# Value product of two attention branches turned round: values stationary, transposed probabilities streaming, two heads in two column halves

## Chip, cores and metric

One core of one Trainium2 chip runs the whole program in one launch. The metric is the device time in microseconds (us) of one execution. Engines are called PE (TensorE), DVE (VectorE), ACT (ScalarE), POOL (GpSimd) and SP (SyncE, which issues the transfers).

## What is computed

One step of a two-layer encoder trunk. 1024 prompt tokens and 64 sample tokens (with 1024 cached keys) pass through an input projection, three parallel branches and an output projection. Branch A is a gated recurrence, branch B attends to the 256 keys chosen by an indexer, branch C is differential attention with two softmax maps per head. B and C have 4 heads of width 64 each. What matters here, cut from the reference:

```
s = einsum('bqhd,bqkhd->bqhk', q, k_sel) * (64 ** -0.5)          # B, kept keys only
p = softmax(s);  o_b = einsum('bqhk,bqkhd->bqhd', p, v_sel)
attn = p0 - lam * p1                                             # C, two maps
o_c = rmsnorm(einsum('bhqk,bkhe->bqhe', attn, v), subln) * (1 - lam_init)
x = x + rmsnorm(concat([y_a, o_b * silu(b_g), o_c * silu(c_g)]) @ w_out)
```

All matrix products around the change are float32.

## The kernel before

The program loops twice (one pass for each layer) over one block in which each engine has its own instruction stream; semaphores tie them together. A layer has a front part (norm, projections, indexer, recurrence, the top-k search on DVE) and the attention part, lines 1213 to 1317 on PE, on which the change works.

**Units.** The attention part runs over 72 units: 9 query tiles in the order 2, 8 (the 64 sample rows), 3, 0, 1, 4, 5, 6, 7, and in each tile four C heads and then four B heads (h = 0 to 3). Prompt tile t attends to t+1 key tiles of 128 keys, the sample tile to 8 cached ones and one of 64. Unit i goes through these steps:
- `qk`: scores into PSUM (PE, L1245, mask L1248 or L1251; two maps for C, one for B), row maximum (DVE, L1057), exponential with row sums (ACT, L818).
- combine (DVE, L422 to L434): reciprocal of the sum; for C also e0 + cf * e1.
- `tr`: PE transposes the probabilities (L1264) in groups of up to four key tiles into the one transpose bank, `tbank`. One copy (L411, ACT for C, DVE for B) takes each group to `pT` in SBUF; only then may the next group be written. Tiles 0 to 3 have one group, 4 to 7 two, the sample tile three.
- `pv`: the value product (L1281). For each key tile the transposed probabilities (128 x 128) are loaded as stationary operand and the 64 value columns of the head stream past; the sum over key tiles builds up in `obank` as 128 queries x 64.
- divide (DVE, L448): `obank` times the reciprocal of the sum, into `yt`; for C also the sum of squares (L452). POOL multiplies by the gates (L639 to L651).
- `ytr`: four transposes of `yt` (L1291) and a copy (ACT, L831), once for each tile; then four `proj` steps (L1313), one for each quarter of the output projection, then square (ACT, L841) and rows (DVE, L1078).

**Order.** `schedule()` (L80) writes the order of the steps by hand, and every engine walks the same list. Step i of its loop issues `qk` of unit i+1, one `proj` quarter if one is waiting, `tr` of unit i, and `pv` of unit i-1: between the first and the second group of `tr` if there are two or three groups, else ahead of the second map of `qk`. A float32 product is recorded as two passes, each with its own weight load; a float32 transpose as one.

```
k0, k1 = 4 * g, min(4 * g + 4, w // P)
ins = copy(pT[i % 2][:, k0:k1, 0:r], src[:, 0:k1 - k0, 0:r])
```

Of the kernel before, what the change touches and what calls it, by code (L numbers as in the profile page):

```python
# [76 lines left out]
YTR = 2  # L77


def schedule():  # L80
# [18 lines left out]
    for i, (t, kind, h) in enumerate(units):  # L99
# [8 lines left out]
        pv = [("pv", i - 1)] if i else []  # L108
# [9 lines left out]
        steps += groups[1:]  # L118
# [3 lines left out]
    steps.append(("pv", len(units) - 1))  # L122
    steps += [("rows", n) for n in finish]
# [29 lines left out]
TJOB = {k: n for n, k in enumerate([s for s in STEPS if s[0] in ("tr", "ytr")])}  # L153
# [6 lines left out]
def build(nc, x0, w_in, acst, gate_w, npost, w_out, ckT, kidxT, vcache,  # L160
# [7 lines left out]
    with ctx:  # L168
# [100 lines left out]
        rden = sm[:, 160:164]  # L269
# [9 lines left out]
        sub2 = sb("sub2", DC)  # L279

# [3 lines left out]
        obank = ps[:, 7 * BANK:7 * BANK + DC]  # L284
# [115 lines left out]
        def evac_pT(eng, copy, i, g):  # L400
# [4 lines left out]
            if i >= 2 and g == 0:  # L405
                eng.wait_ge(o_filled, i - 1)
# [3 lines left out]
            if k1 > k0:  # L410
                ins = copy(pT[i % 2][:, k0:k1, 0:r], src[:, 0:k1 - k0, 0:r])  # L411
            if w % P and k1 < 4 * g + 4 and k1 == w // P:
                ins = copy(pT[i % 2][0:w % P, k1, 0:r], src[0:w % P, k1 - k0, 0:r])
            ins.then_inc(t_drained, 1)

        def combine(dve, link, i, f):
# [8 lines left out]
            rr = [rden[0:r, 2 * (i % 2) + m:2 * (i % 2) + m + 1] for m in range(2)]  # L425
# [10 lines left out]
        def divide(dve, i, link):  # L436
# [4 lines left out]
            dve.wait_ge(o_filled, i + 1)  # L441
            if n >= 2 and kind == "C" and h == 0:
                dve.wait_ge(t_filled, TJOB[("ytr", n - 2)] + 1)
            if kind == "C" and h == 0 and n >= 1:
                dve.wait_ge(y_ready, 2 * n - 1)
            col = (BW if kind == "C" else 0) + DC * h
            yy = yt[n % 2][0:r, col:col + DC]
            vec.tensor_scalar(yy, obank[0:r, :], rden[0:r, 2 * (i % 2):2 * (i % 2) + 1], None,  # L448
                              ALU.mult).then_inc(o_drained, 1)
            dve.wait_ge(o_drained, i + 1)  # L450
            if kind == "C":
                vec.scalar_tensor_tensor(ysq[0:r, :], yy, 1.0 / DC, yy, ALU.mult, ALU.mult,  # L452
# [955 lines left out]
```

## Time and profile before

| what | value |
|---|---|
| median of 3 runs | 2077.38 us (2076.96 to 2079.85) |
| profiled execution, span | 2076.9 us |
| PE busy / weight loads / DVE / ACT / POOL | 90% / 55% / 59% / 26% / 15% |
| mean granted TensorE clock | 0.931 |
| attention part of the first layer | 597 to 1042 us |
| attention part of the second layer | 1630 to 2076 us |

No time of its own beyond the span is recorded for the profiled execution; its span lies 0.5 us under the median of the runs. A row of the profile names engine, line, operation, output and inputs; "128*64" is the part of the array, rows times columns, that an instruction covers.

### The profile page before, as it was taken

The page shows a single profiled execution, that of the slowest core. Times are in us where ns is not written, and L with a number is a line of the kernel's source. Part 1 is how long each engine was busy: PE and PEld are TensorE (multiplying, and loading weights), DVE is VectorE, ACT ScalarE, POOL GpSimd, SP SyncE. Part 2 cuts the span into 40 slices and gives each one's busy share as a digit, 9 for nine tenths or more (in the row PEclk, how much of TensorE's full clock was granted, in tenths as well). Part 3 has the DMA queues.
Part 4 walks back from the last instruction along what each step waited for, and adds up shares of the span by engine and source line. Part 5 has one row for each costly group of instructions (what it writes and reads, how often), then busy time and mean ns, then how long its engine had stood idle before and what let it go on. Part 6 is the DMA issues. An engine that isn't in the chain of part 4 may idle for free. (4 is left out here: it accounts for less than half of the span.)

```text
span 2076.9 us, 21666 instructions
## 1 busy us (share of the span) xinstructions
PE 1871.0 (90%) x7650; PEld 1139.7 (55%) x7650; DVE 1235.4 (59%) x2634; ACT 538.1 (26%) x940; POOL 311.5 (15%) x389
## 2 busy tenths in 40 slices
PE   2999998999988999999839999989999888899997
PEld 2445454558864545666424455535588545566663
DVE  3158997099975445555240699961999644455551
ACT  2054005100023223333020631141010232333330
POOL 1000005040011123110120000052200111221111
PEclk8966999999989999999959679999999999999999
DMA  7000100101040211000150001101100402010000
GB/s 237 24 23 1 41 21 21 41 21 41 21 177 1 82 31 41 21 21 1 41 166 23 21 1 41 41 0 41 41 21 21 178 1 97 16 41 21 21 21 31
DMA packets 21476, 90.79 MB, mean 44 GB/s; under 512 B 4656, under 2 KB 9264, under 8 KB 16368
## 3 DMA queue, kind: packets, MB, share of 16 engines
q1 hardware_dynamic: 21376, 89.44, 12.5%
q8 instruction: 64, 1.05, 0.2%
q14 instruction: 36, 0.29, 0.0%
HBM read 71.30 MB, written 22.59 MB: 45 GB/s over the span
## 5 line engine op out<-in xcount | busy, mean ns | idle before, releaser
L1114 PE MATMUL ps<-r_xn,r_w 128*128 128x512 f32 (+1 forms) x1824 | 604.8, 495 | 9.0 <-ACT r_vg L774 6.5
L1114 PEld LDWEIGHTS ps<-r_xn,r_w 128*128 128x128 f32 x1824 | 304.7, 194 | 309.1 <-issue 306.9
L953 DVE TENSOR_SCALAR_CACHE_REDUCE r_ix<-r_sc,smi 128x384 bf16<-128x384 f32 x434 | 405.3, 999 | 2.2
L1057 DVE TENSOR_REDUCE sm<-ps 128x1 f32<-128x384 f32 (+8 forms) x216 | 174.7, 813 | 175.1 <-PE ps L1251 88.3
L818 ACT ACTIVATE r_sc<-ps,sm 128x384 f32<-128x384 f32 (+8 forms) x216 | 170.3, 789 | 365.9 <-DVE sm L1057 365.1
L1206 PE MATMUL ps<-r_w,r_xn 128*128 128x256 f32 (+1 forms) x1152 | 251.4, 380 | 0.0
L1206 PEld LDWEIGHTS ps<-r_w,r_xn 128*128 128x128 f32 (+1 forms) x1152 | 210.8, 184 | 39.8 <-issue 5.0
L1281 PE MATMUL ps<-r_vg,r_w 128*128 128x64 f32 (+1 forms) x1184 | 154.8, 275 | 20.7 <-DVE r_w L448 11.1
L1245 PE MATMUL ps<-r_qk,r_ix 128*128 128x128 f32 (+4 forms) x608 | 159.2, 395 | 15.7 <-POOL r_ix L602 11.9
L1281 PEld LDWEIGHTS ps<-r_vg,r_w 128*128 128x128 f32 (+1 forms) x1184 | 143.6, 192 | 38.5 <-DVE r_w L411 21.4
L1264 PE MATMUL ps<-ident,r_sc 128*128 128x128 f32 (+1 forms) x720 | 116.9, 271 | 35.3 <-ACT r_w L411 17.1
L1245 PEld LDWEIGHTS ps<-r_qk,r_ix 128*128 128x128 f32 (+1 forms) x608 | 105.3, 200 | 72.9 <-issue 54.6
L1313 PE MATMUL ps<-r_xn,r_ag 128*128 128x512 f32 (+1 forms) x288 | 135.2, 613 | 6.1 <-DVE r_res L1078 6.1
L1313 PE MATMUL ps<-r_xn,r_ax 128*128 128x512 f32 (+1 forms) x288 | 130.7, 596 | 0.0
L448 DVE TENSOR_SCALAR r_w<-ps,sm 128x64 f32<-128x64 f32 (+1 forms) x144 | 40.1, 279 | 150.9 <-PE ps L1281 149.6
L1264 PEld LDWEIGHTS ps<-ident,r_sc 128*128 128x128 f32 (+1 forms) x720 | 81.7, 145 | 83.4 <-issue 35.1
L939 DVE SCALAR_TENSOR_TENSOR r_sc<-r_vg,sm,r_sc 128x384 f32<-128x384 f32 (+6 forms) x98 | 98.7, 1008 | 24.5 <-ACT r_vg L753 16.5
L1098 PE MATMUL ps<-ident,r_vg 128*128 128x128 f32 (+1 forms) x144 | 30.6, 392 | 73.3 <-DVE r_vg L872 73.3
L1012 DVE TENSOR_TENSOR_SCAN r_vg<-r_ax,r_vg 128x1024 f32<-128x1024 f32 x8 | 27.4, 3428 | 110.0 <-POOL r_vg L578 110.0
L1178 PE MATMUL ps<-iks,iqs 128*128 128x384 f32 (+4 forms) x176 | 84.0, 590 | 8.3 <-ACT r_vg L753 6.0
L753 ACT ACTIVATE r_vg<-ps 128x384 f32<-128x384 f32 (+6 forms) x112 | 83.7, 760 | 26.6 <-PE ps L1178 18.7
L1313 PEld LDWEIGHTS ps<-r_xn,r_ag 128*128 128x128 f32 (+1 forms) x288 | 52.0, 190 | 64.7 <-issue 57.9
(173 smaller groups left out, 1833.7 us busy)
## 6 DMA issues: line engine op xcount, KB each, us to landing
r_w<-w_in SPq DMA_DIRECT2D x28, 1024.0 KB, 4.8
r_vg<-y SPq DMA_DIRECT2D x16, 512.0 KB, 3.9
xres<-y SPq DMA_DIRECT2D x16, 512.0 KB, 4.2
r_xn<-w_out SPq DMA_DIRECT2D x2, 4096.0 KB, 12.2
y<-r_res SPq DMA_DIRECT2D x16, 512.0 KB, 2.9
o_k<-r_qk SPq DMA_DIRECT2D x4, 1088.0 KB, 16.3
y<-x SPq DMA_DIRECT2D x8, 512.0 KB, 8.2
r_xn<-ckT SPq DMA_DIRECT2D x2, 2048.0 KB, 7.5
```

The lines of the kernel that those rows point to most:

```text
L753: ins = nc.scalar.activation(dst, src, ACT.Relu, scale=scale)
L818: ins = nc.scalar.activation(ex[2 * (i % 2) + m][0:r, 0:w], on_slot(s, w, r), ACT.Exp, bias=negm[0:r, c:c + 1], accum_out=den[0:r, c:c + 1])
L939: ins = vec.scalar_tensor_tensor(sc[t][0:r, :], src, iw[0:r, t, h:h + 1], sc[t][0:r, :], ALU.mult, ALU.add)
L953: ins = vec.tensor_scalar(unsel[t][0:rows(t), :], sc[t][0:rows(t), :], b, None, ALU.is_ge, ALU.add, accum_out=cnt[0:rows(t), c:c + 1])
L1057: vec.tensor_reduce(negm[0:r, c:c + 1], on_slot(s, w, r), X, ALU.max, negate=True)\
L1114: ins = nc.tensor.matmul(on_slot(key)[:, c0:c0 + cn], w[:, k, P * s:P * (s + 1)], xnT[:, k, c0:c0 + cn], start=(k == 0), stop=(k == KT - 1))
L1178: ins = nc.tensor.matmul(on_slot(key)[:, o:o + kn], q, keys, start=True, stop=True)
L1206: ins = nc.tensor.matmul(on_slot(key)[0:rows(t), BW * (t - t0):BW * (t - t0 + 1)], xnT[:, k, P * t:P * t + rows(t)], w[:, k, :], start=(k ...
L1245: ins = nc.tensor.matmul(out, q, keys, start=True, stop=not (diag or masked is not None))
L1264: ins = nc.tensor.transpose(tbank[0:kn, P * (k - 4 * g):P * (k - 4 * g) + r], ex[2 * (i % 2)][0:r, P * k:P * k + kn], ident[0:r, 0:r])
L1281: ins = nc.tensor.matmul(obank[0:r, :], pT[i % 2][0:kn, k, 0:r], vals, start=(k == 0), stop=(k == nk - 1))
L1313: ins = nc.tensor.matmul(mixb[0:r, part // 2, :], yk[:, P * t:P * t + r], wo[:, k, c0:c0 + BANK], start=(k == 0), stop=(k == KT - 1))
```

## The change

The stationary and the streaming operand of `pv` change places, and `pv` handles two heads. For each key tile the 64 value columns of head h-1 are loaded into the left 64 columns of the array and those of head h into the right 64; the transposed probabilities of either head (128 keys x 128 queries) stream. `obank` then holds, for the two heads one above the other, value columns x queries. A new step `ot` brings that back: ACT copies `obank` to the new tile `yTc`, PE transposes it (one 128 x 128 transpose, new line 1303) into `tbank`, and DVE divides from there, two heads in one step.

In `schedule()`, `pv` is issued in even steps only (for units i-2 and i-1), at the place it had. Odd steps have no `pv`; `ot` of the pair comes at their end, behind the last group of `tr`. `ytr` moves from step 2 to step 4 of a tile.

```
-YTR = 2
+YTR = 4
...
-        pv = [("pv", i - 1)] if i else []
+        pv = [("pv", i - 1)] if i and i % 2 == 0 else []
+        back = [("ot", i - 2)] if i >= 3 and i % 2 else []
...
-        steps += groups[1:]
+        steps += groups[1:] + back
...
-    steps.append(("pv", len(units) - 1))
-    steps += [("rows", n) for n in finish]
+    steps += [("pv", len(units) - 1)] + [("rows", n) for n in finish] + [("ot", len(units) - 1)]
...
-TJOB = {k: n for n, k in enumerate([s for s in STEPS if s[0] in ("tr", "ytr")])}
+TJOB = {k: n for n, k in enumerate([s for s in STEPS if s[0] in ("tr", "ytr", "ot")])}
...
-        pT = [r_w[:, b * NT * P:(b + 1) * NT * P].rearrange("p (k n) -> p k n", k=NT) for b in range(2)]
+        pTf = [r_w[:, b * PAST:(b + 1) * PAST] for b in range(3)]
...
-            dve.wait_ge(o_filled, i + 1)
+            dve.wait_ge(t_filled, TJOB[("ot", i)] + 1)
...
-            vec.tensor_scalar(yy, obank[0:r, :], rden[0:r, 2 * (i % 2):2 * (i % 2) + 1], None,
-                              ALU.mult).then_inc(o_drained, 1)
+            for j in range(2):
+                q = 2 * ((i - 1 + j) % 8)
+                ins = vec.tensor_scalar(yt[n % 2][0:r, col + DC * j:col + DC * (j + 1)], tbank[0:r, DC * j:DC * (j + 1)],
+                                        rden[0:r, q:q + 1], None, ALU.mult)
+            ins.then_inc(t_drained, 1)
...
+                        elif s[0] == "pv":
+                            r = rows(ATT[s[1]][0])
+                            act.wait_ge(o_filled, s[1] // 2 + 1)
+                            if s[1] >= 3:
+                                act.wait_ge(t_filled, TJOB[("ot", s[1] - 2)] + 1)
+                            nc.scalar.copy(yTc[:, 0:r], obank[:, 0:r]).then_inc(o_drained, 1)
...
                             for k in range(nk):
-                                if t < SAMPLE:
-                                    c = {"B": 0, "C": 2}[kind] * BW + DB * h
-                                    vals, kn = vg[:, k, c:c + DB], P
-                                else:
-                                    vals, kn = sample_v(k, kind, h)
-                                ins = nc.tensor.matmul(obank[0:r, :], pT[i % 2][0:kn, k, 0:r], vals,
-                                                       start=(k == 0), stop=(k == nk - 1))
+                                for j in range(2):
+                                    if t < SAMPLE:
+                                        c = {"B": 0, "C": 2}[kind] * BW + DB * (h - 1 + j)
+                                        vals, kn = vg[:, k, c:c + DB], P
+                                    else:
+                                        vals, kn = sample_v(k, kind, h - 1 + j)
+                                    ins = nc.tensor.matmul(obank[DB * j:DB * (j + 1), 0:r], vals,
+                                                           pTf[(i - 1 + j) % 3][0:kn, r * k:r * (k + 1)],
+                                                           start=(k == 0), stop=(k == nk - 1))
                             ins.then_inc(o_filled, 1)
+                        elif s[0] == "ot":
+                            r = rows(ATT[s[1]][0])
+                            pe.wait_ge(t_drained, TJOB[s])
+                            pe.wait_ge(o_drained, s[1] // 2 + 1)
+                            nc.tensor.transpose(tbank[0:r, 0:P], yTc[:, 0:r], ident[:, :]).then_inc(t_filled, 1)
```

Room moves too: the probabilities have three buffers in place of two, the reciprocals eight, the squares of the projection go to a corner of another region, and `ysq` and `yTc` are new tiles.

The order on PE at C heads 1 and 2 of query tile 5 (units 49 and 50; L1264 is `tr`, L1281 `pv`, L1245 and L1251 `qk`, L1313 `proj`), before:

```order
L1264 MATMUL ps<-ident,r_sc 128x128 x4
L1281 MATMUL ps<-r_vg,r_w 128x64 x6
L1264 MATMUL ps<-ident,r_sc 128x128 x2
L1245 MATMUL ps<-r_qk,r_ix 128x512
L1245 MATMUL ps<-r_qk,r_ix 128x128 x2
L1251 MATMUL ps<-chunk,diagm 128x128
L1245 MATMUL ps<-r_qk,r_ix 128x512
L1245 MATMUL ps<-r_qk,r_ix 128x128 x2
L1251 MATMUL ps<-chunk,diagm 128x128
L1313 MATMUL ps<-r_xn,r_ag 128x512 x4
L1264 MATMUL ps<-ident,r_sc 128x128 x4
L1281 MATMUL ps<-r_vg,r_w 128x64 x6
```

and in the changed kernel (L1277 is `tr`, L1295 `pv`, L1303 `ot`, L1258 and L1264 `qk`, L1333 `proj`):

```order
L1277 MATMUL ps<-ident,r_sc 128x128 x6
L1303 MATMUL ps<-ident,yTc 128x128
L1258 MATMUL ps<-r_qk,r_ix 128x512
L1258 MATMUL ps<-r_qk,r_ix 128x128 x2
L1264 MATMUL ps<-chunk,diagm 128x128
L1258 MATMUL ps<-r_qk,r_ix 128x512
L1258 MATMUL ps<-r_qk,r_ix 128x128 x2
L1264 MATMUL ps<-chunk,diagm 128x128
L1333 MATMUL ps<-r_xn,r_ag 128x512 x4
L1277 MATMUL ps<-ident,r_sc 128x128 x4
L1295 MATMUL ps<-r_w,r_vg 64x128 x12
L1277 MATMUL ps<-ident,r_sc 128x128 x2
```

In the odd step the two groups of `tr`, 4 and 2 transposes, now stand side by side with `ot` behind them; the even step has 12 products where it had 6.

On DVE at B heads 1 and 2 of the same tile (units 53 and 54; L1057 is the maximum, L411 the copy out of `tbank`, L448 the divide, L427 the reciprocal), before:

```order
L1057 TENSOR_REDUCE sm<-ps 128x1
L411 COPY r_w<-ps 128x512
L448 TENSOR_SCALAR r_w<-ps,sm 128x64
L411 COPY r_w<-ps 128x256
L427 RECIPROCAL sm<-sm 128x1
L1057 TENSOR_REDUCE sm<-ps 128x1
L411 COPY r_w<-ps 128x512
L448 TENSOR_SCALAR r_w<-ps,sm 128x64
L411 COPY r_w<-ps 128x256
```

and in the changed kernel (L1072, L413, L451, L429 in the same roles, L458 the squares):

```order
L1072 TENSOR_REDUCE sm<-ps 128x1
L413 COPY r_w<-ps 128x512
L413 COPY r_w<-ps 128x256
L451 TENSOR_SCALAR r_w<-ps,sm 128x64 x2
L458 SCALAR_TENSOR_TENSOR ysq,sm<-r_w 128x64 x2
L429 RECIPROCAL sm<-sm 128x1
L1072 TENSOR_REDUCE sm<-ps 128x1
L413 COPY r_w<-ps 128x512
L413 COPY r_w<-ps 128x256
```

The divide moved from between the two copies of every step to behind both copies of the odd one.

## Rows read from the trace of the kernel before

**Rows 1.** The page: busy time of the engines; granted clock in 40 slices.
```profile
PE 1871.0 (90%) x7650; PEld 1139.7 (55%) x7650; DVE 1235.4 (59%) x2634; ACT 538.1 (26%) x940; POOL 311.5 (15%) x389
...
PEclk8966999999989999999959679999999999999999
```
**Rows 2.** The page, costliest groups: busy, mean ns, idle before and releaser.
```profile
L1281 PE MATMUL ps<-r_vg,r_w 128*128 128x64 f32 (+1 forms) x1184 | 154.8, 275 | 20.7 <-DVE r_w L448 11.1
```
**Rows 3.** Timeline, tile 5, C head 1: start us, duration us, engine, line, operation.
```profile
849.10 0.60 PE L1264 MATMUL ps<-ident,r_sc 128*128 128x128 f32 x4
...
849.53 1.45 PE L1281 MATMUL ps<-r_vg,r_w 128*128 128x64 f32 x12
849.73 0.59 ACT L411 COPY r_w<-ps 128x512 f32<-128x512 f32 x1 [1.94 <-PE ps L1264]
...
850.82 0.39 PE L1264 MATMUL ps<-ident,r_sc 128*128 128x128 f32 x2
...
851.24 0.37 ACT L411 COPY r_w<-ps 128x256 f32<-128x256 f32 x1 [0.92 <-PE ps L1264]
```
**Rows 4.** Timeline, tile 5, C head 3: square of the projection ahead of the copy.
```profile
865.43 0.60 PE L1264 MATMUL ps<-ident,r_sc 128*128 128x128 f32 x4
...
865.63 1.02 ACT L841 ACTIVATE r_w<-ps 128x1024 bf16<-128x1024 f32 x1 [1.45 <-PE ps L1313]
...
866.64 0.58 ACT L411 COPY r_w<-ps 128x512 f32<-128x512 f32 x1
...
867.27 0.44 PE L1264 MATMUL ps<-ident,r_sc 128*128 128x128 f32 x2
```
**Rows 5.** Timeline, tile 5, B head 1: copy by DVE.
```profile
874.59 0.63 PE L1264 MATMUL ps<-ident,r_sc 128*128 128x128 f32 x4 [0.36 <-DVE sm L427]
...
875.25 0.69 DVE L411 COPY r_w<-ps 128x512 f32<-128x512 f32 x1
...
876.34 0.39 PE L1264 MATMUL ps<-ident,r_sc 128*128 128x128 f32 x2
```
**Rows 6.** Timeline, tile 5, B head 3: copy behind two maxima of the next tile.
```profile
883.46 0.61 PE L1264 MATMUL ps<-ident,r_sc 128*128 128x128 f32 x4
...
884.67 0.68 DVE L411 COPY r_w<-ps 128x512 f32<-128x512 f32 x1
...
885.40 0.44 PE L1264 MATMUL ps<-ident,r_sc 128*128 128x128 f32 x2
```
**Rows 7.** Groups by shape, first layer's attention: copies of one and three key tiles.
```profile
L411 ACT COPY r_w<-ps 128x384 f32<-128x384 f32 x8 | 3.8, 474 | 4.2 <-PE ps L1264 4.2
...
L411 ACT COPY r_w<-ps 128x128 f32<-128x128 f32 x8 | 2.1, 265 | 10.9 <-PE ps L1264 10.9
```
**Rows 8.** Timeline of PE, sample tile.
```profile
646.09 0.46 PE L1264 MATMUL ps<-ident,r_sc 64*128 64x64 f32 x4 [1.20 <-ACT r_w L411]
647.01 0.24 PE L1264 MATMUL ps<-ident,r_sc 64*64 64x64 f32 x1 [0.46 <-ACT r_w L411]
...
660.44 1.15 PE L1281 MATMUL ps<-r_xn,r_w 128*64 128x64 f32 x16
```
**Rows 9.** Timeline of PE, where array shapes 128*128 and 128*64 follow each other.
```profile
621.66 0.50 PE L1264 MATMUL ps<-ident,r_sc 128*128 128x128 f32 x3
622.09 1.93 PE L1245 MATMUL ps<-r_xn,r_ix 128*64 128x512 f32 x4
623.86 0.28 PE L1245 MATMUL ps<-r_qk,r_ix 128*64 128x64 f32 x2
624.06 0.88 PE L1281 MATMUL ps<-r_vg,r_w 128*128 128x64 f32 x6
```
**Rows 10.** Windows: stretch, length, busy of PE, PEld, DVE, ACT, POOL, clock, DMA, GB/s.
```profile
635.00:640.00 5.00, 3.99 (x9) 1.60 (x10) 1.82 (x4) 1.08 (x5) 0.01 (x1) 0.50 0.00 0
...
750.00:755.00 5.00, 2.76 (x21) 2.06 (x19) 3.92 (x15) 0.92 (x4) 2.63 (x5) 0.94 0.00 0
755.00:760.00 5.00, 5.00 (x24) 3.96 (x24) 2.79 (x11) 2.04 (x8) 4.57 (x6) 0.72 0.10 24
```

More of the change, by code:

```diff
@@ L248, in build @@
         ring = [r_w[:, b * KT * UW:(b + 1) * KT * UW].rearrange("p (k n) -> p k n", k=KT) for b in range(RING)]
-        pT = [r_w[:, b * NT * P:(b + 1) * NT * P].rearrange("p (k n) -> p k n", k=NT) for b in range(2)]
-        yt = [r_w[:, 2 * NT * P + b * 512:2 * NT * P + (b + 1) * 512] for b in range(2)]
-        ysq = r_w[:, 2 * NT * P + 1024:2 * NT * P + 1024 + DC]
-        mixsq = r_w[:, :].bitcast(bf16)[:, 2 * (2 * NT * P + 1024 + DC):2 * (2 * NT * P + 1024 + DC) + DM]
+        pTf = [r_w[:, b * PAST:(b + 1) * PAST] for b in range(3)]
+        yt = [r_w[:, 3 * PAST + b * 512:3 * PAST + (b + 1) * 512] for b in range(2)]
+        mixsq = r_xn[:, :].bitcast(bf16)[:, 2 * KT * DM:2 * KT * DM + DM]
         mixsq2 = mixsq.rearrange("p (s b) -> p s b", s=2)
@@ L279, in build @@
         sub2 = sb("sub2", DC)
+        ysq = sb("ysq", DC)
+        yTc = sb("yTc", P)
         ps = ctx.enter_context(nc.psum_tensor("ps", [P, 8 * BANK], f32))
@@ L404, in evac_pT @@
             eng.wait_ge(t_filled, TJOB[("tr", i, g)] + 1)
-            if i >= 2 and g == 0:
-                eng.wait_ge(o_filled, i - 1)
+            if i >= 3 and g == 0:
+                eng.wait_ge(o_filled, (i - 3) // 2 + 1)
             k0, k1 = 4 * g, min(4 * g + 4, w // P)
@@ L410, in evac_pT @@
             if k1 > k0:
-                ins = copy(pT[i % 2][:, k0:k1, 0:r], src[:, 0:k1 - k0, 0:r])
+                dst = pTf[i % 3][:, r * k0:r * k1].rearrange("p (k n) -> p k n", k=k1 - k0)
+                ins = copy(dst, src[:, 0:k1 - k0, 0:r])
             if w % P and k1 < 4 * g + 4 and k1 == w // P:
-                ins = copy(pT[i % 2][0:w % P, k1, 0:r], src[0:w % P, k1 - k0, 0:r])
+                ins = copy(pTf[i % 3][0:w % P, r * k1:r * (k1 + 1)], src[0:w % P, k1 - k0, 0:r])
             ins.then_inc(t_drained, 1)
@@ L424, in combine @@
             d = [den[0:r, (f + m) % 4:(f + m) % 4 + 1] for m in range(2)]
-            rr = [rden[0:r, 2 * (i % 2) + m:2 * (i % 2) + m + 1] for m in range(2)]
+            rr = [rden[0:r, 2 * (i % 8) + m:2 * (i % 8) + m + 1] for m in range(2)]
             if kind == "B":
@@ L440, in divide @@
             vec = nc.vector
[L441 to L442 removed]
+            dve.wait_ge(t_filled, TJOB[("ot", i)] + 1)
+            if n >= 2 and kind == "C" and h == 1:
                 dve.wait_ge(t_filled, TJOB[("ytr", n - 2)] + 1)
[L444 removed]
+            if kind == "C" and h == 1 and n >= 1:
                 dve.wait_ge(y_ready, 2 * n - 1)
[L446 to L453 removed]
+            col = (BW if kind == "C" else 0) + DC * (h - 1)
+            for j in range(2):
[3 more added lines that the diff above has]
+            ins.then_inc(t_drained, 1)
+            dve.wait_ge(t_drained, TJOB[("ot", i)] + 1)
+            if kind == "C":
+                for j in range(2):
+                    yy = yt[n % 2][0:r, col + DC * j:col + DC * (j + 1)]
+                    ins = vec.scalar_tensor_tensor(ysq[0:r, :], yy, 1.0 / DC, yy, ALU.mult, ALU.mult,
+                                                   accum_out=msc[0:r, h - 1 + j:h + j])
+                    if j == 0:
+                        link(ins)
+                ins.then_inc(yh_ready, 1)
         with nc.Fori(0, DEPTH) as layer:
@@ L525, in _ @@
                     finish(0)
-                    sp.wait_ge(o_filled, last + 1)
+                    sp.wait_ge(o_filled, last // 2 + 1)
                     sp.dma_start(wo, w_out[layer]).then_inc(wo_in, 16)
@@ L1065, in _ @@
                                 evac_pT(dve, vec.tensor_copy, i, g)
-                            if g == 0 and i >= 1:
-                                divide(dve, i - 1, link)
-                        elif s[0] == "pv" and s[1] == len(ATT) - 1:
+                        elif s[0] == "ot":
                             divide(dve, s[1], link)
```

17 lines of the change are left out of this document (9 added, 8 removed).

## Prediction

> **What bounds the kernel now.** I read the page first. PE is busy 90% of the span, DVE 59%, ACT 26% [rows 1]: a saving counts if it is PE's, and a wait counts if PE stands in it. Then the costliest groups: the value product is 1440 recorded passes in both layers, 1184 of them in this row and 256 for the cached values, and PE idles only 20.7 us ahead of the 1184 [rows 2]. The overlapping durations there say nothing of throughput, so I went to the timeline. At tile 5, C head 1, twelve passes take 1.45 us [rows 3]. The last lasts about 0.27 us, so the step from pass to pass is (1.45 - 0.27) / 11 = 0.107 us. In this stretch PE goes from `tr` to `pv` to `tr` to `qk` with no gap: PE's issue order is the critical path. The copy of the first group runs from 849.73 to 850.32 while `pv` is issued from 849.53 to 850.82 [rows 3]. So `pv` has two roles: it costs 1.29 us and it covers a wait.
>
> **Step 1, cheaper passes.** The pass count stays 1440: two heads, each with its own values and probabilities, for every key tile. What changes is the shape: 64 columns to load, 128 to stream, and two heads in separate halves of the array. No row shows two halves at work. The nearest rows on either side: the sample tile loads 64 columns and streams 64, sixteen passes in 1.15 us, (1.15 - 0.22) / 15 = 0.062 us each [rows 8]; the transposes stream 128 columns at (0.60 - 0.27) / 3 = 0.11 us [rows 3], the price if the halves take turns. With overlap, two passes of 128 columns fit into 0.107 us, 0.054 each, which is under what the sample rows show for a 64-column load. I take 0.062. Tiles 0 to 7 have 36 key tiles x 8 heads x 2 layers x 2 passes = 1152 passes: 1152 x (0.107 - 0.062) = **-51.8 us**. The other end is 0. The Trainium skill, "TensorEngine Tiling (Array Packing)", section "When to Use Tiling", names this very swap for a free dimension of 64 and gives up to 2x. By that, half of 0.107 us would go from each of the 1152 passes, about 62 us. The sum keeps the value from the row.
>
> **Step 2, changing the shape of the array.** Each `pv` of tiles 0 to 7 now goes from 128*128 to 128*64 and back, 32 pairs x 2 layers = 64 times. Going in, the last transpose starts at 621.66 + 0.50 - 0.27 = 621.89 and the next instruction at 622.09, 0.20 in place of 0.11; coming out, 623.92 to 624.06, 0.14 [rows 9]. That is 0.09 + 0.03: 64 x 0.12 = **+7.7 us**. The same page of the Trainium skill, section "Key Properties", says that a change of mode drains the engine. A drain by a whole transpose of 0.27 us, twice, would be about 0.33 us per pair and +21 us; the rows show less, so the trace decides.
>
> **Step 3, the transpose back.** 72 x 0.107 = **+7.7 us** on PE. ACT's 72 copies to `yTc` (128 x 128, 0.27 us [rows 7]) lie beside PE's `qk`: they follow `pv` in the even step and are wanted at the end of the odd one. On ACT each delays the copy of the second group by 0.27 us; in an even step nothing on PE asks for that group soon. Cost 0.
>
> **Step 4, the cover that is gone.** In odd steps of the four tiles with two groups, `pv` no longer stands between the groups, and PE waits for the copy:
> - C head 1: transposes 0.60, start of the copy 0.03 later, copy 0.59, next transpose 0.05 after it: 1.27 from the group's start, of which 3 x 0.11 + 0.11 = 0.43 is issue. Wait 0.84 [rows 3, 4].
> - C head 3: square stands ahead of the copy on ACT; the second group starts 867.27 - 865.43 = 1.84 after the first [rows 4]. Wait 1.41, of which 0.12 was there already: 1.29.
> - B head 1: DVE's copy ends at 875.94; 875.99 - 874.59 = 1.40 [rows 5]. Wait 0.97.
> - B head 3: two maxima of the next tile stand ahead of the copy; 885.40 - 883.46 = 1.94 [rows 6]. Wait 1.51, less 0.21 already there: 1.30.
>
> Sum 4.40 us, x 4 tiles x 2 layers = **+35.2 us**.
>
> **Step 5, the wait ahead of `ot`.** `ot` writes `tbank` and so waits until the group just issued has been copied out. For a last group of m key tiles the wait is transposes + 0.03 + copy + 0.05, less its own issue: with copies of 0.27, 0.37, 0.47 and 0.59 us [rows 3, 7], 0.51, 0.62, 0.73 and 0.84 us for m = 1 to 4, 2.70 together. Tiles 4 to 7 have one of each m and four pairs: 2.70 x 4 x 2 = **+21.6 us**. Tiles 0 to 3 likewise, **+21.6 us**; but there PE already waits ahead of `pv` (most of the 20.7 us [rows 2]), and half of those places are gone: **-10 us**.
>
> **Step 6, the sample tile.** Its passes stay at 0.062 us. Its third group has one short transpose; from the second group to the third PE waited 0.46 us [rows 8], and ahead of `ot` it will wait about 0.4 more: 8 x 0.4 = 3. B heads 1 and 3 lose their cover, about 1 us x 4 = 4, and a little comes back from the 64-row part. **+5 us**.
>
> **Step 7, the clock.** After PE stood still for 2.6 us the clock was 0.50 of full for 5 us; after a stretch with PE busy 2.76 of 5 us it was 0.72 [rows 10]. These are mixtures of the levels 1.2 and 2.4 GHz. A fall costs 1.4 to 3 us. More idle time in the sample tile and in the B heads of tiles 0 and 1 should bring one or two more falls per layer: **+6 us**, bounds 0 and +24 (eight more).
>
> **At nothing.** DVE has the same divides and squares, two together; they stand ahead of the next reciprocal and maximum, about 1.2 us for a C pair, while PE issues the next `qk`; without that cover the next `tr` would come later by as much. POOL multiplies one step later and `ytr` two steps later, so it still finds `yt` ready; it waited for a copy before and does now. SP's load of the output weights waits for the last sample `pv`, at the same step, and the first `proj` still comes four steps later. PE's last two units end in `ot`, ahead of the four `proj` quarters of an earlier tile, which hide DVE and POOL.
>
> **Sum.** -51.8 + 7.7 + 7.7 + 35.2 + 21.6 + 21.6 - 10 + 5 + 6 = **+43 us**. The profiled execution spans 2076.9 us, 0.5 under the median, so I forecast 2077.4 + 43 = **2120 us**.
>
> **Rivals.**
> - *The halves take turns* (the change does not do what it says). Passes stay at 0.107 us, the gain of 51.8 is absent; some 6 us of it would hide in waits that are there anyway (behind rows in B heads, in the sample tile's C heads). 2166 us. For: no row shows two halves at once. Against: the rows for 64-column loads show that load and stream of one half overlap. Chance 0.17. If load and stream did not overlap either, a pass would cost up to 0.062 + 0.107 = 0.17 us, and the time would be about 2240; 0.02.
> - *The clock falls in every B part.* PE's share there drops towards that of 750 to 755 us [rows 10]; 8 prompt tiles x 2 layers x 2 to 2.5 us more, about +35: 2155 us. Against: the C parts with projections fill PE. Chance 0.11.
> - *The new waits replace later ones, and it is faster.* PE standing at `tr` lets DVE and ACT catch up, so that waits of PE for maxima, reciprocals and free score slots vanish. The place is the B heads, where reciprocal and copy already hold PE up [rows 5]. It decides once more than 43 of the 78 us of waits in steps 4 and 5 are absorbed. If 55 are: 2065 us. Against: where `proj` fills PE there is nothing to absorb, and the waits known from rows are small: 20.7 us ahead of `pv` in both layers [rows 2], counted in step 5 already. Chance 0.08.
>
> **Numbers.** The forecast has 0.62, the rivals 0.38. Its own range is 2095 to 2145: step 1 between 0.054 and 0.07 us a pass, steps 4 and 5 within a fifth. For 8 in 10 it reaches up to the first rival and not to the double one: 2092 to 2170. A measurement of this kernel can tell 0.2%, 4 us, from no change. Faster by more: 0.08. Within 0.2%: 0.04, the waits just balancing the gain. Slower: 0.88.
>
> **What would show it.** In the timeline after: 24 passes of tile 5 in about 1.5 us (step 1; about 2.6 if the halves take turns); 0.6 to 1.5 us of idle ahead of the second group of `tr` in odd steps, put down to the copy (step 4); 0.5 to 0.8 us ahead of the transpose back (step 5), some 40 us of idle for that line in all; PE's busy share down to about 87%; no new row in which DVE waits long for `qk`. The forecast is wrong if the idle ahead of `tr` and `ot` together stays under 40 us, or if the passes are not cheaper.

## The result and the profile after

| kernel | median us | lowest to highest | ratio to before (95%) |
|---|---|---|---|
| before | 2077.17 (4 runs) | 2074.67 to 2079.85 | |
| after | 2142.43 (4 runs) | 2142.03 to 2143.76 | 1.0313 (1.0298 to 1.0328) |

The change costs 65 us. The profiled execution after took 2142.03 us and spans 2140.0, 63.1 more than the span of 2076.9 before. The page after, to be set beside [rows 1]:

```profile
PE 1856.8 (87%) x7722; PEld 1081.0 (51%) x7722; DVE 1221.4 (57%) x2634; ACT 549.5 (26%) x1012; POOL 310.3 (15%) x389
...
PEclk9966999999988989999869689999999989999999
```

PE works 14 us less than before and the program lasts 63 us longer: the time is in waits and in the clock, not in products. The costliest groups by line say which products wait (busy us, mean ns, then the idle time ahead and who ended it):

```profile
L1277 PE MATMUL ps<-ident,r_sc 128*128 128x128 f32 (+1 forms) x720 | 121.4, 278 | 77.3 <-ACT r_w L413 34.8 <-DVE r_w L413 33.9 <-DVE sm L429 3.9
...
L1295 PE MATMUL ps<-r_w,r_vg 128*64 128x128 f32 (+1 forms) x1184 | 85.2, 290 | 0.0
L1295 PEld LDWEIGHTS ps<-r_w,r_vg 128*64 128x64 f32 (+1 forms) x1184 | 67.8, 144 | 15.4 <-issue 10.3 <-DVE r_w L451 4.0 <-ACT r_w L413 0.4
...
L1303 PE MATMUL ps<-ident,yTc 128*128 128x128 f32 (+1 forms) x72 | 25.2, 350 | 46.3 <-DVE r_w L413 21.5 <-ACT r_w L413 21.4 <-DVE r_w L415 1.2
```

The same view of the kernel before has this for `tr`:

```profile
L1264 PE MATMUL ps<-ident,r_sc 128*128 128x128 f32 (+1 forms) x720 | 116.9, 271 | 35.3 <-ACT r_w L411 17.1 <-DVE r_w L411 13.1 <-DVE sm L427 3.9
```

PE's idle time ahead of `tr` rose from 35.3 to 77.3 us, and `ot` brought 46.3 us of its own. The 20.7 us ahead of `pv` [rows 2] are gone: its row has 0.0, and what is left is 4.4 us in which its weight loads wait for DVE and ACT, so 16 to 21 us came back. Together these are +68 to +72 us of waiting, against a value product whose busy time fell from 154.8 to 85.2.

The windows of the two attention parts, before (stretch, length, busy of PE, PEld, DVE, ACT, POOL, clock, DMA share, GB/s):

```profile
597.92:1035.14 437.22, 399.62 (x1992) 250.37 (x1992) 207.94 (x500) 134.50 (x302) 80.26 (x128) 0.97 0.13 45
1628.29:2067.08 438.79, 400.22 (x1992) 249.40 (x1992) 207.74 (x500) 134.39 (x302) 80.14 (x128) 0.97 0.13 45
```

and after:

```profile
600.52:1072.58 472.06, 397.75 (x2028) 223.54 (x2028) 201.83 (x500) 140.49 (x338) 79.62 (x128) 0.93 0.12 42
1664.62:2130.49 465.87, 390.69 (x2028) 219.59 (x2028) 201.72 (x500) 140.39 (x338) 79.58 (x128) 0.95 0.12 43
```

876.0 us became 937.9: 61.9 of the 63.1 us lie here. The granted clock fell too. As a measure of what that takes I use length times (1 - clock), called **clock loss** below. It is an estimate, and a high one, since a low clock costs nothing while PE waits; the clock is printed to 0.01, so a layer's loss is good to 2.4 us and the sum of both to 5. Before it is 437 x 0.03 + 439 x 0.03 = 26 us; after, 472 x 0.07 + 466 x 0.05 = 56 us. Read from windows of 5 us each and added up, where the rounding averages out, the losses are 25 and 58 us; this is called the finer reading.

**One odd step of tile 5 after, C head 1** (the timeline: start us, duration us, engine, line, operation, in brackets the idle time ahead and who ended it; before, the same place is [rows 3]):

```profile
868.17 0.60 PE L1277 MATMUL ps<-ident,r_sc 128*128 128x128 f32 x4
...
868.80 0.58 ACT L413 COPY r_w<-ps 128x512 f32<-128x512 f32 x1 [1.94 <-PE ps L1277]
...
869.44 0.44 PE L1277 MATMUL ps<-ident,r_sc 128*128 128x128 f32 x2 [0.68 <-ACT r_w L413]
...
869.92 0.37 ACT L413 COPY r_w<-ps 128x256 f32<-128x256 f32 x1 [0.53 <-PE ps L1277]
...
870.34 0.33 PE L1303 MATMUL ps<-ident,yTc 128*128 128x128 f32 x1 [0.46 <-ACT r_w L413]
...
870.51 1.47 PE L1258 MATMUL ps<-r_qk,r_ix 128*128 128x512 f32 x6
```

From the first transpose to the second group 869.44 - 868.17 = 1.27 us pass, and `ot` stands once more for the copy of the second group. PE and ACT take turns on one bank, and nothing else is queued between.

**The cheaper passes**, same view, two even steps of tile 5: in the first `pv` still serves the last pair of tile 4, with five key tiles and so 20 passes, in the second a pair of tile 5 with 24:

```profile
859.86 0.60 PE L1277 MATMUL ps<-ident,r_sc 128*128 128x128 f32 x4
860.39 1.31 PE L1295 MATMUL ps<-r_w,r_vg 128*64 128x128 f32 x20
861.63 0.44 PE L1277 MATMUL ps<-ident,r_sc 128*128 128x128 f32 x2
...
899.79 1.53 PE L1295 MATMUL ps<-r_w,r_vg 128*64 128x128 f32 x24
```

A pass takes (1.53 - 0.27) / 23 = 0.055 us, by the 20 as well ((1.31 - 0.27) / 19), where it took 0.107 [rows 3], though it now streams twice the columns.

The sample tile's passes became cheaper too. They load and stream 64 columns as before, but now for two heads, in either half alternately:

```profile
656.53 1.15 PE L1295 MATMUL ps<-r_w,r_xn 128*64 128x64 f32 x32
```

32 passes take the 1.15 us that 16 took [rows 8]: (1.15 - 0.22) / 31 = 0.030 us each where it was 0.062.

**The clock**, windows at the end of the first layer after:

```profile
1030.00:1035.00 5.00, 2.49 (x17) 1.64 (x17) 2.62 (x6) 0.00 (x0) 0.00 (x0) 0.84 0.00 0
1035.00:1040.00 5.00, 4.54 (x33) 3.63 (x30) 0.48 (x2) 0.27 (x1) 0.36 (x1) 0.50 0.01 3
```

In the last units PE waits for a reciprocal, a copy and another copy in turn (0.94, 0.79 and 0.78 us) and is busy 2.49 of 5 us; behind that the granted clock is 0.50, the level of 1.2 GHz. The same 32 passes, ahead of the fall and behind it:

```profile
1027.62 1.97 PE L1295 MATMUL ps<-r_w,r_vg 128*64 128x128 f32 x32
...
1034.39 3.68 PE L1295 MATMUL ps<-r_w,r_vg 128*64 128x128 f32 x32
```

### The profile page after: what moved, and what is told of

It is laid out like the page before. It is cut to its first block and busy times, and to the rows that moved or that the text cites. A ratio compares the mean times of both kernels' runs of the same rounds, so it can differ in the third digit from the quotient of the medians.

```text
span 2140.0 us, 21908 instructions
## 1 busy us (share of the span) xinstructions
PE 1856.8 (87%) x7722; PEld 1081.0 (51%) x7722; DVE 1221.4 (57%) x2634; ACT 549.5 (26%) x1012; POOL 310.3 (15%) x389
## 5 line engine op out<-in xcount | busy, mean ns | idle before, releaser
L1072 DVE TENSOR_REDUCE sm<-ps 128x1 f32<-128x384 f32 (+8 forms) x216 | 173.5, 812 | 198.5 <-PE ps L1261 96.1
L1277 PE MATMUL ps<-ident,r_sc 128*128 128x128 f32 (+1 forms) x720 | 121.4, 278 | 77.3 <-ACT r_w L413 34.8
L1258 PE MATMUL ps<-r_qk,r_ix 128*128 128x128 f32 (+4 forms) x608 | 162.5, 404 | 16.5 <-POOL r_ix L611 11.7
L1277 PEld LDWEIGHTS ps<-ident,r_sc 128*128 128x128 f32 (+1 forms) x720 | 80.5, 143 | 143.7 <-issue 49.5
L1258 PEld LDWEIGHTS ps<-r_qk,r_ix 128*128 128x128 f32 (+1 forms) x608 | 109.1, 207 | 77.5 <-issue 59.4
L1333 PE MATMUL ps<-r_xn,r_ag 128*128 128x512 f32 (+1 forms) x288 | 134.6, 611 | 9.3 <-DVE r_res L1091 8.4
L451 DVE TENSOR_SCALAR r_w<-ps,sm 128x64 f32<-128x64 f32 (+1 forms) x144 | 34.2, 279 | 171.5 <-PE ps L1303 171.5
L1333 PE MATMUL ps<-r_xn,r_ax 128*128 128x512 f32 (+1 forms) x288 | 130.6, 596 | 0.0
L1111 PE MATMUL ps<-ident,r_vg 128*128 128x128 f32 (+1 forms) x144 | 31.5, 401 | 75.5 <-DVE r_vg L887 75.5
L413 DVE COPY r_w<-ps 128x512 f32<-128x512 f32 (+3 forms) x112 | 59.8, 534 | 55.9 <-PE ps L1277 55.9
L1258 PE MATMUL ps<-r_qk,r_sc 128*128 128x512 f32 (+3 forms) x224 | 88.6, 486 | 0.0
L1333 PEld LDWEIGHTS ps<-r_xn,r_ag 128*128 128x128 f32 (+1 forms) x288 | 51.9, 189 | 69.1 <-issue 57.8
```

What stands on the lines that cost most here:

```text
L413: ins = copy(dst, src[:, 0:k1 - k0, 0:r])
L1072: vec.tensor_reduce(negm[0:r, c:c + 1], on_slot(s, w, r), X, ALU.max, negate=True)\
L1258: ins = nc.tensor.matmul(out, q, keys, start=True, stop=not (diag or masked is not None))
L1277: ins = nc.tensor.transpose(tbank[0:kn, P * (k - 4 * g):P * (k - 4 * g) + r], ex[2 * (i % 2)][0:r, P * k:P * k + kn], ident[0:r, 0:r])
L1333: ins = nc.tensor.matmul(mixb[0:r, part // 2, :], yk[:, P * t:P * t + r], wo[:, k, c0:c0 + BANK], start=(k == 0), stop=(k == KT - 1))
```

## Experiments

Experiments 1 to 5 differ from after by the one edit shown; 6 joins two of them, and 7 to 9 add one edit to 6. "Clock loss" and attention part (both layers together) are read as above, from each kernel's profiled execution; the medians and ratios are those of the runs. The kernel before ran again beside each group of experiments, with medians from 2076.5 to 2077.4 us.

| kernel | median us (runs) | ratio to before (95%) | attention, us | clock loss, us |
|---|---|---|---|---|
| before | 2077.17 (4) | | 876.0 | 26 |
| after | 2142.43 (4) | 1.0298 to 1.0328 | 937.9 | 56 |
| heads in turn | 2166.44 (4) | 1.0420 to 1.0455 | 963.4 | 48 |
| own bank | 2085.50 (6) | 1.0025 to 1.0050 | 886.2 | 44 |
| projection between | 2120.33 (4) | 1.0192 to 1.0226 | 920.9 | 51 |
| filled waits | 2123.32 (4) | 1.0211 to 1.0245 | 922.5 | 32 |
| early group | 2133.22 (4) | 1.0233 to 1.0309 | 931.7 | 51 |
| bank + projection | 2061.26 (5) | 0.9906 to 0.9956 | 859.8 | 39 |
| all three | 2071.84 (10) | 0.9952 to 0.9990 | 869.2 | 43 |
| early head 3 alone | 2068.67 (12) | 0.9944 to 0.9973 | 870.0 | 44 |
| bank + projection, filled | 2056.36 (6) | 0.9876 to 0.9923 | 855.9 | 30 |

By the finer reading the clock losses are, in the order of the table, 25, 58, 44, 44, 52, 35, 53, 35, 46, 46 and 30 us. After's profiled execution is also 3 to 7 us longer than those of experiments 1 to 9 ahead of the attention part of the first layer, where no edit reaches; so for differences to after the attention parts are the better measure.

### 1. Do the two column halves really overlap?

The loops over key tiles and heads change places, so that all passes of one head come ahead of those of the other; the number and shape of the passes stay.

```
-                            for k in range(nk):
-                                for j in range(2):
+                            for j in range(2):
+                                for k in range(nk):
```

> The changed kernel with the two loops of the value product exchanged: all key tiles of the first head, then all of the second, so that no two passes in a row use different halves of the array. Same instructions, same waits. Theory (the passes are cheap because the two halves work at the same time): a pass of tiles 0 to 7 goes from about 0.055 to about 0.107 us, 1152 x 0.052 = +60 us, some 10 us of it hidden in waits that are there anyway: 2185 to 2205 us. Rival (the passes are cheap because only 64 columns are loaded, whatever half they go to): 0.055 to 0.062 us a pass, 2140 to 2150 us.

2166.44 us, 24 more than after, between the ranges of the two theories. Timeline of tile 5:

```profile
889.45 0.60 PE L1277 MATMUL ps<-ident,r_sc 128*128 128x128 f32 x4
889.98 2.46 PE L1295 MATMUL ps<-r_w,r_vg 128*64 128x128 f32 x24
892.45 0.44 PE L1277 MATMUL ps<-ident,r_sc 128*128 128x128 f32 x2
```

A pass takes (2.46 - 0.27) / 23 = 0.095 us in turn and 0.055 when the halves alternate: the overlap is real and depends on the order of the passes. 1152 x 0.040 would be +46 us, and the sample tile's 256 passes, whose busy time doubles from 9.2 to 18.5 us, add about 9. Only 24 show (25 in the attention parts). A longer `pv` covers more and keeps PE busier: idle ahead of `tr` is 69.8 us here against 77.3, and the clock loss is lower by 8 us, 14 by the finer reading. That still leaves some 8 us of the difference unnamed.

### 2. The wait ahead of `ot`

`ot` gets its own 128 columns in the bank of `obank`, with semaphores of its own, and so no longer waits for the copy of the group before it.

```
-TJOB = {k: n for n, k in enumerate([s for s in STEPS if s[0] in ("tr", "ytr", "ot")])}
+TJOB = {k: n for n, k in enumerate([s for s in STEPS if s[0] in ("tr", "ytr")])}
...
+        bbank = ps[:, 7 * BANK + P:7 * BANK + 2 * P]
...
+                                pe.wait_ge(b_drained, i // 2)
...
-                            pe.wait_ge(t_drained, TJOB[s])
                             pe.wait_ge(o_drained, s[1] // 2 + 1)
-                            nc.tensor.transpose(tbank[0:r, 0:P], yTc[:, 0:r], ident[:, :]).then_inc(t_filled, 1)
+                            nc.tensor.transpose(bbank[0:r, 0:P], yTc[:, 0:r], ident[:, :]).then_inc(b_filled, 1)
```

The wait on `b_drained` stands ahead of `pv`. DVE's divide reads `bbank` and counts `b_drained`; POOL and ACT wait on the new pair.

> The changed kernel with the transpose back written to free columns of the bank that holds the value product, in place of the transpose bank; it no longer waits for a copy out of the transpose bank. Theory (step 5 of the prediction: the wait ahead of the transpose back is time lost on PE): the 45 us of idle at that line vanish, and with them some of the half-clock time: 2142 - 45 = 2097 us, down to 2085 if the clock recovers too. Rival (the wait only moves: PE would meet DVE or ACT a step later): the time stays above 2125 us and the idle shows at the transposes of the probabilities.

2085.50 us, 57 less than after (52 in the attention parts): nearly the whole loss is this one shared bank. The groups by line and the timeline at C head 1 of tile 5:

```profile
L1305 PE MATMUL ps<-ident,yTc 128*128 128x128 f32 (+1 forms) x72 | 21.1, 293 | 0.7 <-ACT yTc L841 0.7
```

```profile
851.78 0.60 PE L1279 MATMUL ps<-ident,r_sc 128*128 128x128 f32 x4
...
853.05 0.44 PE L1279 MATMUL ps<-ident,r_sc 128*128 128x128 f32 x2 [0.68 <-ACT r_w L415]
853.33 0.27 PE L1305 MATMUL ps<-ident,yTc 128*128 128x128 f32 x1
853.43 1.47 PE L1260 MATMUL ps<-r_qk,r_ix 128*128 128x512 f32 x6
```

The idle time ahead of `ot` goes from 46.3 to 0.7 us (-45.6). The step from `ot` to the next product falls from 0.17 to 0.10 us, since a product that PE had stood for took 0.33 us and not 0.27 (72 x 0.07 = -5). From start to start the wait had cost more than its idle time, some 61 us for all 72 (worked out below, at step 5). On the other side the row of `pv` has 9.8 us of idle time where it had 0.0, and the waits for a free score slot, for the output weights and ahead of `tr` grew by 7.5 us together. That is -61 - 5 + 10 + 7.5 = -48 of the 52, which leaves some 4 us for the clock, whose loss fell by 12 in the high estimate. The rival, that the wait would come back at `tr`, is refuted: `tr` waits 78.8 us here against 77.3.

### 3. The cover that is gone, C heads

In odd steps with two groups the projection quarter goes between the groups and not ahead of them: work that is there anyway covers the copy.

```
-        steps += nxt[1:] + fill + groups[:1]
+        late = fill if i % 2 and len(groups) > 1 else []
+        steps += nxt[1:] + (fill if not late else []) + groups[:1] + late
```

> The changed kernel with the quarter of the projection moved in odd steps of tiles 4 to 7 from ahead of the first group of transposes to between the first and the second. Theory (step 4: the copy of the first group is uncovered): the waits of 0.7 us (C head 1) and 1.2 us (C head 3) at the second group go, 8 x 1.9 = -15 us: 2127 us. Rival (the projection covered the exponential before, so the wait only moves to the first group): 2138 to 2145 us.

2120.33 us, -22 (-17 in the attention parts), where -15 was expected. Idle time of `tr` on ACT's copies fell from 34.8 to 19.6 us. But `ot` now waits 27.3 us for ACT's copies where it waited 21.4, so part of the wait moved one place on. The waits of `tr` and `ot` fell by 8 us together (77.3 to 63.4, 46.3 to 52.4) and the clock loss by 5; what else went isn't named.

### 4. How much is the clock?

Products of the identity with itself, into columns that nothing reads, are issued where PE would stand: three ahead of the second group in odd steps, one or two ahead of `ot`. No wait is removed; PE is only busy in it.

```
+                            if g == 1 and i % 2 and i >= 3:
+                                junk(3, i - 1)
...
+                            junk(2 if (nk - 1) % 4 else 1, s[1] + 2)
```

> The changed kernel with 3 products of 128 x 128 of the identity with itself put where PE waits ahead of the second group in odd steps, and 1 or 2 where it waits ahead of the transpose back; they go to columns nobody reads. Every wait stays. Theory (the miss against my sum is TensorE's clock, which falls in the waits): the clock of the attention parts rises from about 0.93 to 0.96 or more and the time falls by 8 to 25 us, to 2117 to 2134 us, though PE has more to do. Rival (the clock has no part in it; waits alone): 2142 us or up to 10 us more, as the added products do not quite fit into the waits.

2123.32 us, -19 (-15 in the attention parts), with more for PE to do. The windows of its attention parts:

```profile
595.56:1053.11 457.55, 408.92 (x2258) 245.50 (x2268) 201.93 (x500) 140.45 (x338) 79.86 (x128) 0.97 0.12 43
1645.80:2110.78 464.98, 414.40 (x2258) 246.55 (x2268) 201.62 (x500) 140.29 (x338) 79.84 (x128) 0.96 0.12 43
```

PE is busy 35 us longer than after (823 against 788) and the parts are 15 us shorter. The 480 added passes only took the place of idle time (77.3 to 50.8 us ahead of `tr`, 46.3 to 18.4 ahead of `ot`), and the clock loss fell from 56 to 32 us (58 to 35 by the finer reading). The busy time of `tr` and `ot` fell by 2.7 us together (121.4 to 119.9, 25.2 to 24.0), so little can come from products that no longer start behind a wait. Nothing else that could shorten the program shows in the profile. So the clock has a share in the loss: 15 us of it in the attention parts came back, net of what the added passes cost where they were longer than the wait.

### 5. The cover that is gone, B heads

In odd B steps the first group goes ahead of the next unit's scores and the second behind them, instead of both side by side behind them; DVE's combine moves forward with the first.

```
+        early = i % 2 and kind == "B" and len(groups) > 1 and not fill and nxt
+        if early:
+            steps += groups[:1]
         steps += nxt[:1]
+        if early:
+            steps += groups[1:]
...
-        steps += groups[1:] + back
+        steps += ([] if early else groups[1:]) + back
```

> The changed kernel with one thing moved: in odd steps of B heads (tiles 4 to 7 and the sample tile) both groups of transposes stand around the score product of the next unit (first group, product, second group) in place of behind it. Theory (step 4, B heads: the copy is late because a row maximum stands ahead of it on DVE, and nothing on PE covers it): about 1.2 to 1.4 us for each of 16 steps in tiles 4 to 7 and some 0.5 us for 4 of the sample tile, -15 to -22 us: 2120 to 2127 us. Rival (the first group now waits for the exponential, so the wait only moves ahead of it): 2138 us or more.

2133.22 us, -9 with runs from 2127 to 2137: less than the 15 to 22 us of the theory, and not the rival's time either. The waits of `tr` for DVE's copies fell from 33.9 to 14.6 us, those for the reciprocal rose from 3.9 to 8.9, and those for ACT's copy behind `ytr` from 0.7 to 7.8: issued early, the first group comes before its probabilities are ready.

### 6. Two edits together

Experiments 2 and 3 in one kernel.

> The changed kernel with both edits that worked: own bank for the transpose back, and the projection between the groups of odd steps. Theory (the waits stand one behind the other on PE, so their removals add): 2142 - 57 - 22 = 2063 us. Rival (both edits won by letting the clock recover, which counts once): 2075 us or more.

2061.26 us: 2142 - 57 - 22 = 2063, so the two add up, as the theory had it, and the turned value product is now faster than the kernel before (interval 0.9906 to 0.9956). The place of the earlier excerpts, C head 1 of tile 5:

```profile
841.69 0.61 PE L1280 MATMUL ps<-ident,r_sc 128*128 128x128 f32 x4
842.13 3.60 PE L1336 MATMUL ps<-r_xn,r_ax 128*128 128x512 f32 x8
845.57 0.38 PE L1280 MATMUL ps<-ident,r_sc 128*128 128x128 f32 x2
845.79 0.27 PE L1306 MATMUL ps<-ident,yTc 128*128 128x128 f32 x1
```

No brackets: PE stands nowhere in this step.

### 7 and 8. Adding the early groups

Experiment 5's edit on top of experiment 6, first for all odd B steps, then for head 3 only (`and h == 3` in the condition).

> The two edits and the early first group of B heads together. Theory: 2063 - 18 = 2045 us, so that the turned product is faster than the kernel before once no wait is uncovered. Rival (DVE becomes the bound of the B heads): 2058 to 2063 us.

> The kernel of the own bank and the projection between (2061 us), with the first group of transposes early in odd steps of B head 3 alone. With the early group at both odd B heads the time was 2072 us. Theory (at B head 1 the early group runs into the copy of the attention output that the step before has just put into the transpose bank; head 3 has no such step before it): head 3 alone gains some of its 1.3 us x 8: 2051 to 2058 us. Rival (an early group harms in general, since it then waits for the reciprocal behind the exponential): 2063 to 2068 us.

2071.84 and 2068.67 us, 11 and 7 more than without it, and slower than theory and rival had it both times, the second by under 1 us. PE's waits by line and releaser (total us, count, longest), bank + projection:

```profile
PE ps L1280 <- DVE r_w L416: 35.0, 36, 1.5
...
PE ps L1261 <- ACT r_sc L830: 7.0, 13, 1.3
```

and all three:

```profile
PE ps L1288 <- DVE r_w L421: 14.5, 18, 1.3
...
PE ps L1288 <- DVE sm L437: 10.6, 18, 0.9
PE ps L1269 <- ACT r_sc L835: 9.4, 19, 1.3
PE ps L1288 <- ACT r_ax L854: 8.1, 14, 0.7
```

20 us of waiting for copies are gone; the row for the reciprocal (10.6) was 1.9, the one for the copy of `ytr` (8.1) was 1.0, and that for a free score slot rose by 2.4. All told, PE's idle time ahead of `tr` fell by 5 us only (63.4 to 58.4), while the kernel became 11 us slower (9 in the attention parts). The finer reading points at the rest: the clock loss rose from 35 to 46 us in both kernels, and PE is busy 766 and 764 us in the attention parts where it was 754, with the same passes. No run fills the waits of these two kernels, so that the clock is the cause is read from the profiles and not tested. That head 3 was the harmless half of the edit, as I had thought when I ran it alone, is refuted.

### 9. Filled waits on the best kernel

Four identity products ahead of the second group, only in odd B steps and in the sample tile, on top of experiment 6.

```
+                            if g == 1 and i % 2 and i >= 3 and (ATT[i][1] == "B" or i < 20):
+                                junk(4, i - 1)
```

> The kernel of the own bank and the projection between (2061 us), with 4 products of the identity with itself (0.86 us) put into the waits of 1.2 us and more that are left: ahead of the second group in odd steps of B heads and of the sample tile. Theory (clock): the loss to the half clock in the attention parts, some 20 us per layer in (1 - clock) x time, falls by a third and the time by 3 to 10 us: 2051 to 2058 us. Rival (the clock of what is left is set by the start of the attention part, where nothing was added): 2060 to 2063 us.

2056.36 us, the fastest of the study, with clocks of 0.96 and 0.97:

```profile
596.53:1023.82 427.29, 386.19 (x2114) 228.55 (x2124) 200.02 (x500) 139.34 (x338) 79.66 (x128) 0.96 0.13 46
1616.20:2044.84 428.64, 384.31 (x2114) 226.04 (x2124) 199.92 (x500) 139.26 (x338) 79.60 (x128) 0.97 0.13 47
```

Against before the gain is clear (0.9876 to 0.9923). The time lies in the range expected (2051 to 2058 us). Against experiment 6 it is 5 us by the medians (4 in the attention parts, and 5 in the finer clock loss), and the two intervals overlap a little, so this last step is likely and not settled.

## Why the prediction was right and wrong

The direction, the range and the bound were right: PE's issue order is the critical path, and the waits that the change makes on it outweigh the cheaper passes. The sum came to +43 and the runs to +65. The range of 2095 to 2145 us holds 2142.4 by under 3 us, and partly by luck: the terms of steps 5 and 7 were too small by 24 us together, which step 1, step 6 and the waits that go offset in part. Term by term, forecast beside what the profile after shows:

| term | forecast | read after |
|---|---|---|
| step 1, passes | -51.8 | 1152 x (0.107 - 0.055) = -60 |
| step 2, array shape | +7.7 | +15 |
| step 3, transpose back | +7.7 | 72 x 0.17 = +12 |
| step 4, cover gone | +35.2 | +38.5 |
| step 5, wait ahead of `ot` | +43.2 | +58 |
| step 5, waits that go | -10 | -21 to -25 |
| step 6, sample tile | +5 | +2 (waits +10, passes -8) |
| step 7, clock | +6 | +15, from experiment 4 |
| at nothing, other waits | 0 | +8 |
| sum | +43 | +64 to +68, measured +63 in the profile, +65 by the runs |

**Step 7 was too small.** It took the clock for a side effect of single long stalls: "one or two more falls per layer", +6 us, bound 24. The clock loss grew by 30 us, but that is a high estimate. Experiment 4 gave back 15 us by filling some of the waits, and the other rows of the table leave 10 to 14 of the 62 us in the attention parts. So 10 to 15 us is the better reading: above the forecast and within its bound. The step had named the sample tile and tiles 0 and 1, where the clock of the first layer went from 0.91, 1.00 and 0.95 to 0.84, 0.92 and 0.89. It had not thought of the last tile, which went from 1.00 to 0.90 and has the largest single loss (8 us). What it missed is that steps 4 and 5 themselves cut PE's work by waits of 0.5 to 1.5 us at short distances; I had looked only at the waits' own length. Why tiles 4 and 5, with such waits too, stayed at 1.00 is not tested, and the two layers, with nearly the same waits, lost 34 and 24 us by the finer reading. The rival "the clock falls in every B part" had the falls in the wrong places, and its price of 35 us was too high where mine was too low.

**Step 1** had the right mechanism; the size was off by 0.007 us a pass, towards the lower end of 0.054. I took the sample tile's rows for a floor of the weight load [rows 8], and they weren't one: with the two halves alternating these very passes take 0.030 us. The sign that I named, 24 passes in about 1.5 us, was that of 0.054 us a pass; my own 0.062 would have been 1.7. The Trainium skill, "TensorEngine Tiling (Array Packing)", names this swap in the section "When to Use Tiling" and gives up to 2x in the section "Theoretical Speedup"; the trace agrees here, 0.107 to 0.055 us.

**Step 2** was too low. Going in, the last transpose starts at 859.86 + 0.60 - 0.27 = 860.19 and `pv` at 860.39: 0.20 us, as read in [rows 9]. Coming out, the last pass starts at 861.43 and the transpose at 861.63, again 0.20 us where a pass takes 0.055. That is 0.09 + 0.145 = 0.235 us for each pair, 64 x 0.235 = 15 us. The forecast had read 0.14 us for the way out from another pair of products, and took off a step of 0.11 us where a pass at the new pace takes 0.055.

**Step 3** was 0.17 us for each transpose and not 0.107. Experiment 2, where it doesn't wait, gives 0.10: the difference is what a product costs behind a wait.

**Step 4** is borne out by its own working, and three of its four places came as forecast or close: C head 1 has 1.27 us from group to group, B head 3 1.94 as forecast (1.82 in tile 4), and C head 3 1.84:

```profile
884.09 0.60 PE L1277 MATMUL ps<-ident,r_sc 128*128 128x128 f32 x4
884.29 1.02 ACT L856 ACTIVATE r_xn<-ps 128x1024 bf16<-128x1024 f32 x1 [1.45 <-PE ps L1333]
885.30 0.58 ACT L413 COPY r_w<-ps 128x512 f32<-128x512 f32 x1
885.93 0.44 PE L1277 MATMUL ps<-ident,r_sc 128*128 128x128 f32 x2 [1.24 <-ACT r_w L413]
```

B head 1 took 1.81 and not 1.40:

```profile
894.70 0.60 PE L1277 MATMUL ps<-ident,r_sc 128*128 128x128 f32 x4
894.90 0.96 DVE L1072 TENSOR_REDUCE sm<-ps 128x1 f32<-128x768 f32 x1 [2.30 <-PE ps L1261]
895.78 0.68 DVE L413 COPY r_w<-ps 128x512 f32<-128x512 f32 x1
896.51 0.44 PE L1277 MATMUL ps<-ident,r_sc 128*128 128x128 f32 x2 [1.21 <-DVE r_w L413]
```

The transposes no longer wait for the reciprocal as in [rows 5], so they start while DVE still works on the next unit's maximum, and the copy queues behind that. This adds 0.41 x 8 = 3.3 us. In all, idle time ahead of `tr` grew by 42.0 us, of which 35 lie in the prompt tiles and 7 in the sample tile. The corrected step says 38.5 for the prompt tiles, since it counts from start to start: at C head 1 that is 1.27 - 0.43 = 0.84 us of lost time, where the bracket has 0.68. The idle time begins only at the end of the last transpose, 0.27 us after its start, and without the wait the next product would have started 0.11 us after it.

**Step 5** has the largest miss. The forecast's wait counts from start to start, less the issue of the last group. Read that way at C head 1 of tile 5 it is 870.34 - 869.44 - 0.22 = 0.68 us, though the bracket has 0.46. In tiles 4 to 7 the waits are 0.57, 0.69, 0.80 and 0.90 us behind ACT's copies and 0.60, 0.75, 0.88 and 1.01 behind DVE's, for m = 1 to 4, where the sum had 0.51, 0.62, 0.73 and 0.84: +24.9 us and not 21.6. The group itself stood behind a wait and is longer by some 0.05 us (0.44 for 0.38 or 0.39), and DVE's copies take longer than ACT's, whose times I had used. In tiles 0 to 3 it is +31.5 and not 21.6, since some copies there queue behind other work of their engine, as in tile 1:

```profile
793.48 0.33 PE L1303 MATMUL ps<-ident,yTc 128*128 128x128 f32 x1 [1.25 <-ACT r_w L413]
```

The tail adds 1.3. The 46.3 us of idle time for all 72 look like the forecast's 43.2 + 3, but they measure something shorter. The part that comes back was 21 us of idle time ahead of `pv`, some 25 from start to start, not 10. This wait had a cheap remedy that the forecast didn't price: experiment 2 gives back 57 us by 128 other columns.

**Step 6** said that the sample tile's passes stay at 0.062 us. They went to 0.030: 256 x 0.032 = -8 us. The waits grew by more than the forecast had, 7 us of idle time ahead of `tr` and 3.6 ahead of `ot` (start to start), and the two nearly cancel.

**The other rivals.** That the halves take turns is refuted by the 0.055 us, and experiment 1 shows what turns cost: 0.095 us a pass and 24 us, not 0.107 and 46. Its time of 2166 us is that of experiment 1, but by chance, since that sum had other terms. That the new waits replace later ones is refuted: the idle time ahead of `tr` and `ot` together grew by 88 us, and only 16 to 21 went elsewhere. It holds for a part alone, and the other way round: where a wait was removed, a later one came in its place (experiments 3, 5 and 7).

**At nothing** nearly held. Among PE's waits `tr` for DVE's combine is new (3.6 us in all), `ytr` waits 11.3 us for a copy where it waited 9.0, and `proj` 8.4 us for DVE's rows where it waited 6.1. The forecast had none of these 8 us. The agreement of the table with +63 is good to some 5 to 10 us only, since several rows are read at one place and multiplied.

## What to carry to other kernels

A product that stands between two steps of a hand-over is also the cover of that hand-over: before making it cheaper or moving it, name what fills its place, and price the bank, the copy and the issue order along with the products. A new step that writes PSUM should get columns and semaphores of its own, not the next turn in a busy bank (in experiment 2 `pv`, which writes the same bank, still waits until they are read); here that alone decided between 3.1% slower and 0.4% slower, and with a projection quarter as new cover the turned product was 0.7% faster than before. And here many short waits on PE cost more than their length, since the granted clock fell with them: price the clock from the number of waits, not only from the longest one.

## What the hardware showed that I had not expected

- Two heads' passes in the two column halves, 64 columns loaded and 128 streamed, float32, took 0.055 us each when the halves alternate and 0.095 us when one half runs to its end first. With 64 streamed it was 0.030 us, against 0.062 when only one half was used.
- A change between the array shapes 128*128 and 128*64 took 0.20 us from start to start both ways, about 0.24 us more per pair than no change. The Trainium skill, "TensorEngine Tiling (Array Packing)", section "Key Properties", says that a change of mode drains the engine; waiting for a whole transpose of 0.27 us each way would be more than the rows have.
- Adding 480 useless passes to PE made the program 19 us faster (15 in the attention parts): they stand in waits, and the granted clock in the attention parts rose from 0.93 and 0.95 to 0.97 and 0.96.
- A product that PE had stood for takes 0.33 us where one in a stream takes 0.27.
